# Eight value tiles opened in banks of their own, half weight tiles, and a half-sized first transfer, in a one-layer hybrid trunk on eight cores

## The chip, the cores and the metric

The kernel runs on all 8 cores of one Trainium2 chip, the same program on each; the cores exchange nothing. Core c owns the tokens c, c+8, c+16 and so on, 256 of the 2048. A run's time is that of the slowest core in device microseconds. The trace shows one execution, core by core, on the slowest of them (core 3) unless a core is named.

## The reference, cut to what matters

```python
h = rmsnorm(x, norm_attn_g)                       # x: 2048 x 1024
proj = h @ w_in                                   # dq dk dv sq sk sv, 512 columns each
dq, dk = partial_rope(dq), partial_rope(dk)
d_out = rmsnorm((softmax(dq1 dk1) - lam * softmax(dq2 dk2)) @ dv) * (1 - lambda_init)
A[t,s] = sigmoid(z[t,s]) * prod over s<j<t of (1 - sigmoid(z[t,j]));  s_out = rmsnorm(A @ sv)
x = x + concat(d_out, s_out) @ w_out
x = x + (silu(h2 @ w_gate) * (h2 @ w_up)) @ w_down   # h2 = rmsnorm(x)
return rmsnorm(x, final_norm_g)
```

Every core projects keys and values for all 2048 tokens and queries for its own 256, and then does attention, output projection and SwiGLU for its own tokens.

## The kernel before, in words

All matrix products keep close to float32 precision: each operand is split into a high part (rounded to fp32r by a ScalarE copy) and a low part (the remainder, by VectorE), and a product is three matmuls, high by high, low by high, high by low. Each engine has its instructions written in one fixed order, with semaphore waits; nothing reorders them. SP issues nearly all transfers, in order, and an issue that doesn't fit into its queue holds up what is behind it.

**Projection, start.** Tokens come in four blocks of 512; a block is eight chunks of 128 features, loaded two chunks (512 KB) at a time. A weight tile is 1024 features by 128 columns (512 KB), eight chunks. SP issues chunks 0 and 1, both halves of weight tile 0, then chunks 2 to 7. ScalarE splits chunk 0, both weight halves, then chunks 1 to 7 (`split_x`, `split_w` in `scalar`); VectorE follows in the same order. TensorE's unit 0 takes the chunks one by one, three matmuls each, and waits for the low part of each chunk, and for the low part of the second weight half ahead of chunk 4. The first chunk's split also waits for `g_attn`, a small load on ScalarE's queue.

**Projection, weights.** 40 units (one weight tile by one block, or by the core's own 256 tokens) go through 18 weight loads. Loads 0 to 3 are two half transfers, the others one (`W_HALVES`). Two raw buffers alternate, so load i waits for the low parts of load i-2.

**Values.** 32 tiles (two groups of 512 columns by 16 token tiles) of 24 matmuls each: `v_products(m, c)` is the three matmuls of tile m and chunk c. A weight chunk has to be split before its first use, and the last four chunks of group 0 get free room only when the projection has ended. The first four tiles are opened together in four PSUM banks, chunk by chunk (all four tiles on chunk 0, then on chunk 1, ...); the others follow one by one, each in the bank of the tile four before it, after `copy_v` has emptied that. The other four banks (`wide`) hold the last projection units until VectorE has scaled them.

**Handing over to attention.** Attention has steps of 128 queries by 1024 keys. In the first eight pairs' half ("sticks", steps 0 to 23) a step is: `score` on TensorE into one of two `wide` buffers, a sigmoid on ScalarE (`gate_of`), a scan on VectorE into a `product` buffer, a difference on GpSimd (`differ`) into `attn`, a transpose (`turn`) on TensorE, two copies on ScalarE, and `apply` with the values. Score i waits for scan i-2. `EARLY_STEPS = 2` scores stand between value tiles, ahead of tiles 30 and 31; all three `product` buffers lie where token blocks 2 and 3 of the projection lie, so the first scan waits for the last value tile. `load_first` puts the first attention loads between the value stores on SP: keys 0 and 1 after tile 20; keys 2 and values 0 and 1 after tile 24; queries 0 and values 2 after tile 27; queries 1 to 3 after tile 28. After the last store SP waits until all value stores have landed and loads `g_mix`, which VectorE wants ahead of step 5's scan.

Of the kernel before, what the change touches and what calls it, by code (L numbers as in the profile page):

```python
# [7 lines left out]
F32 = mybir.dt.float32  # L8
# [66 lines left out]
W_HALVES = 4  # L75
# [21 lines left out]
EARLY_STEPS = 2  # L97
# [24 lines left out]
def project_programs(nc, ctx, C, D, base):  # L122
# [67 lines left out]
    v_bank = C["turn"] + C["out_bank"]  # L190
# [4 lines left out]
    diag_made, spread, row_made = sem("diag_made"), sem("spread"), sem("row_made")  # L195
    w_loaded = [[sem(f"w_loaded{s}{half}") for half in range(2)] for s in range(2)]
# [44 lines left out]
    def sync(sp, load_first):  # L241
# [8 lines left out]
        def load_w(i):  # L250
# [5 lines left out]
            for half in range(2):  # L256
                if i >= 2:
                    sp.wait_ge(w_lo_made, 2 * (i - 2) + half + 1)
                chunks = slice(4 * half, 4 * half + 4)
                sp.dma_start(w_raw[i % 2][:, chunks, :], D["w_qk"][unit_at(W_LOAD[i][0])[0]][:, chunks, :]).then_inc(w_loaded[i % 2][half], 16)  # L260
# [40 lines left out]

        load_x(0, 0)
        load_w(0)
        for s in range(1, SUBS):
            load_x(0, s)
# [100 lines left out]
    def scalar(act, first_gate):  # L406
        def split_x(g, kc):
            if g == OWN_SEG:
                act.wait_ge(own_loaded[kc // 4], 16)
            else:  # L410
                act.wait_ge(x_loaded[kc // 2], 16 * (g + 1))
# [24 lines left out]
        def split_w(n):  # L436
# [5 lines left out]
            for half in range(2):  # L442
                chunks = slice(4 * half, 4 * half + 4)
                if n < W_HALVES or half == 0:
                    act.wait_ge(w_loaded[n % 2][half], 16 * (n // 2 + 1))
                act.activation(w_hi[w_slot(n)][:, chunks, :], w_raw[n % 2][:, chunks, :], ACT.Copy).then_inc(w_hi_made, 1)
# [29 lines left out]
        def copy_v(m):  # L476
# [6 lines left out]
            act.activation(v_out[m % 4][:], v_bank[m % 4][:], ACT.Copy, scale=C["rstd_col"][:, TILES + t:TILES + t + 1]).then_inc(v_copied, 1)  # L483
# [5 lines left out]
        split_w(0)  # L489
        split_x(0, 1)  # L490
        for kc in range(2, KC):
            split_x(0, kc)
        split_w(1)
# [44 lines left out]
    def vector(dve):  # L538
# [9 lines left out]
        def split_w(n):  # L548
            for half in range(2):
                chunks = slice(4 * half, 4 * half + 4)  # L550
                dve.wait_ge(w_hi_made, 2 * n + half + 1)
                dve.tensor_tensor(w_lo[w_slot(n)][:, chunks, :], w_raw[n % 2][:, chunks, :], w_hi[w_slot(n)][:, chunks, :].bitcast(F32),  # L552
                                  ALU.subtract).then_inc(w_lo_made, 1)
# [97 lines left out]
        for kc in range(KC):  # L651
            split_x(0, kc)
            if kc == 0:
                split_w(0)
# [36 lines left out]
    def tensor(pe, first_score):  # L691
# [39 lines left out]
        def v_products(m, c):  # L731
            group, t = divmod(m, TOK_TILES)
            b, cols = t // 4, slice(t % 4 * P, (t % 4 + 1) * P)
            if t == 0:
# [1002 lines left out]
```

## Time and profile before

| what | value |
|---|---|
| time, median of 3 runs | 802.31 us (802.03 to 804.35) |
| the profiled execution's own time | 804.5 us |
| its span (core 3) | 802.7 us |
| spans of the eight cores | 793.7 to 802.7 us |
| busy share of the span | PE 94%, PEld 82%, DVE 54%, ACT 41%, POOL 18% |
| granted TensorE clock, mean of core 3 | 0.984 |

The span runs from a core's first to its last instruction; the execution's time has 1.8 us more around it. The stages of core 3: projection to 235 us, values to 417 us, sticks to about 500 us, differential steps and output projection to 611 us, SwiGLU to the end.

### The profile page before, as it was taken

How to read it: one execution, taken by the hardware profiler on the slowest of the kernel's cores; microseconds unless marked ns; L12 is line 12 of the kernel's file. 1: busy time of each engine (PE TensorE's matmuls, PEld its weight loads, DVE VectorE, ACT ScalarE, POOL GpSimd, SP SyncE). 2: the span in 40 equal slices, each digit the busy share in tenths (PEclk: the TensorE clock that was granted, in tenths of full speed). 3: DMA queues.
4: the chain of work that ended last, by engine and by line, in shares of the span. 5: the costliest groups of instructions: out<-in, count | busy, mean ns of one | idle time of the engine just before them, and what ended most of it. 6: DMA issues, size and time to landing. Idle time of an engine off the chain costs nothing.

```text
span 802.7 us, 11339 instructions; the slowest of 8 cores (793.7 to 802.7 us)
## 1 busy us (share of the span) xinstructions
PE 757.3 (94%) x4384; PEld 662.1 (82%) x4384; DVE 432.7 (54%) x587; ACT 325.8 (41%) x569; POOL 143.5 (18%) x130
## 2 busy tenths in 40 slices
PE   4999989999998999999979999998999999999997
PEld 2878768888886888888858998777889999999996
DVE  4686776446765000200018877788555665655654
ACT  5654463111123111311125666677654534434433
POOL 1244520133311000000006565201012000000000
PEclk9999988999999999999998999999999999999999
DMA  6637357343364711139964587675362565565521
GB/s 190 184 121 224 121 204 244 113 110 145 118 204 128 248 42 51 53 89 226 251 200 112 138 201 170 136 186 214 106 210 72 192 191 202 161 197 194 167 97 52
DMA packets 63749, 125.77 MB, mean 157 GB/s; under 512 B 6704, under 2 KB 26928, under 8 KB 63568
## 3 DMA queue, kind: packets, MB, share of 16 engines
q1 hardware_dynamic: 61552, 123.49, 51.7%
q10 hardware_dynamic: 2048, 1.41, 0.6%
q8 instruction: 35, 0.57, 0.3%
q0 software_dynamic: 96, 0.14, 0.1%
q14 instruction: 18, 0.15, 0.1%
HBM read 95.24 MB, written 28.61 MB: 154 GB/s over the span
## 4 chain that ended last, share of the span: by engine, by line
PE 54%; DVE 11%; issue 5%; DMA 5%; POOL 4%; ACT 3%; SPq 3%; DVEq 0%; ACTq 0%; POOLq 0%
PE turn L742 10%; PE out L742 9%; PE out L1625 8%; PE turn L1625 8%; PE wide L1400 7%; PE out L1030 5%; PE wide L983 4%; DMA p_swapped<-p_raw 2%; PE turn L1015 2%; SPq L277 2%; POOL p_swapped L381 1%; DVE p_out L609 1%; DVE p_raw L604 1%; PE wide L1409 1%; DMA p_wraw<-in_w_qk 1%
## 5 line engine op out<-in xcount | busy, mean ns | idle before, releaser
L707 PE MATMUL wide<-p_hhi,p_whi 128*128 128x512 f32 x184 | 74.9, 407 | 13.5 <-DVE p_wlo L552 8.7
L1434 DVE TENSOR_TENSOR f_wlo<-f_wraw,f_whi 128x1024 fp32r<-128x1024 f32 x66 | 77.3, 1220 | 11.0 <-ACT f_whi L1430 11.0
L1251 POOL TENSOR_TENSOR a_attn<-a_product 128x1024 f32<-128x1024 f32 x24 | 45.4, 1893 | 200.9 <-DVE a_product L1149 200.9
L1030 PEld LDWEIGHTS out<-a_v,a_attnt 128*128 128x128 f32 x576 | 71.1, 195 | 6.5 <-issue 3.4
L707 PE MATMUL wide<-p_hhi,p_wlo 128*128 128x512 f32 x184 | 72.9, 396 | 0.0
L707 PE MATMUL wide<-p_hlo,p_whi 128*128 128x512 f32 x184 | 72.9, 396 | 0.0
L1030 PE MATMUL out<-a_v,a_attnt 128*128 128x64 f32 (+1 forms) x576 | 70.3, 276 | 2.3 <-ACT a_attnt L1079 1.2
L983 PE MATMUL wide<-a_k,a_q 128*128 128x512 f32 x192 | 59.0, 435 | 11.8 <-ACT a_probs L1071 5.8
L457 ACT ACTIVATE p_out<-p_raw 128x512 fp32r<-128x512 f32 (+1 forms) x40 | 23.2, 586 | 113.0 <-DVE p_raw L604 89.2
L1430 ACT ACTIVATE f_whi<-f_wraw 128x1024 fp32r<-128x1024 f32 x66 | 65.1, 1043 | 0.0
L707 PEld LDWEIGHTS wide<-p_hhi,p_whi 128*128 128x128 f32 x184 | 35.3, 192 | 23.4 <-DVE p_wlo L552 8.7
L742 PE MATMUL turn<-p_vhi,p_hhi 128*128 128x512 f32 x128 | 50.0, 391 | 3.4 <-DVE p_vlo L614 3.4
L1079 ACT ACTIVATE a_attnt<-turn 128x512 f32<-128x512 f32 x72 | 39.2, 597 | 32.9 <-PE turn L1015 32.9
L983 PEld LDWEIGHTS wide<-a_k,a_q 128*128 128x128 f32 x192 | 34.7, 200 | 21.2 <-issue 16.4
L1625 PE MATMUL turn<-f_h2hi,f_whi 128*128 128x256 f32 x176 | 50.0, 284 | 0.3 <-DVE f_h2lo L1515 0.3
L1625 PE MATMUL out<-f_h2hi,f_whi 128*128 128x256 f32 x176 | 49.9, 283 | 0.0
L742 PE MATMUL out<-p_vhi,p_hhi 128*128 128x512 f32 x128 | 49.8, 389 | 0.0
L742 PE MATMUL turn<-p_vhi,p_hlo 128*128 128x512 f32 x128 | 49.8, 389 | 0.0
L742 PE MATMUL turn<-p_vlo,p_hhi 128*128 128x512 f32 x128 | 49.8, 389 | 0.0
L1625 PE MATMUL out<-f_h2lo,f_whi 128*128 128x256 f32 x176 | 49.8, 283 | 0.0
L1625 PE MATMUL out<-f_h2hi,f_wlo 128*128 128x256 f32 x176 | 49.8, 283 | 0.0
L742 PE MATMUL out<-p_vhi,p_hlo 128*128 128x512 f32 x128 | 49.8, 389 | 0.0
(188 smaller groups left out, 1826.7 us busy)
## 6 DMA issues: line engine op xcount, KB each, us to landing
k_scratch<-p_out SPq DMA_DIRECT2D x32, 512.0 KB, 3.8
a_k<-k_scratch SPq DMA_DIRECT2D x32, 512.0 KB, 9.9
f_wraw<-in_w_gate SPq DMA_DIRECT2D x22, 512.0 KB, 3.5
f_wraw<-in_w_up SPq DMA_DIRECT2D x22, 512.0 KB, 5.0
f_wraw<-in_w_down SPq DMA_DIRECT2D x22, 512.0 KB, 5.0
p_xraw<-in_x_all SPq DMA_DIRECT2D x16, 512.0 KB, 5.3
v_scratch<-p_vout SPq DMA_DIRECT2D x32, 256.0 KB, 2.0
a_v<-v_scratch SPq DMA_DIRECT2D x8, 1024.0 KB, 6.7
```

Source lines behind the costliest of these rows:

```text
L277: sp.dma_start(swap_room(o)[to:to + ROT, 0:width_of(o)], raw[o % 2][source:source + ROT, 0:width_of(o)])\
L457: act.activation(out_hi[o % 2][:, 0:w], raw[o % 2][:, 0:w], ACT.Copy).then_inc(out_hi_made, 1)
L707: mm = pe.matmul(bank[o % BANKS][:, 0:w], w_part[s][:, c, :], h_part[:, c, :], start=(c == 0 and i == 0), stop=(c == KC - 1 and i == 2))
L742: mm = pe.matmul(v_bank[m % 4][:], h_part[b][:, c, cols], w_part[c][:], start=(c == 0 and i == 0), stop=(c == KC - 1 and i == 2))
L983: mm = pe.matmul(out, query, keys, start=part == 0, stop=part == 1)
L1030: mm = pe.matmul(o_bank[n % 2][:, cols], attn_t[2 * (u["u"] % 2) + half][:, j * P:(j + 1) * P], v_sb[g % V_RING][:, u["c"] * CHUNK_TILES + ...
L1079: act.activation(attn_t[2 * (u["u"] % 2) + half][:], turn_bank[half][:], ACT.Copy).then_inc(S["evacuated"], 1)
L1251: pool.tensor_tensor(attn[i % ATTN_RING][:], held[:, at_col + 1:at_col + CHUNK + 1], held[:, at_col:at_col + CHUNK], ALU.subtract)\
L1400: mm = pe.matmul(z[t][:, cols], left, right[:, cols], start=False, stop=last and i == 2)
L1430: eng.activation(w_hi[q % RING][:], w_raw[q % RING][:], ACT.Copy).then_inc(S["w_hi"], 1)
L1434: dve.tensor_tensor(w_lo[q % RING][:], w_raw[q % RING][:], w_hi[q % RING][:].bitcast(F32), ALU.subtract).then_inc(S["w_lo"], 1)
L1625: mm = pe.matmul(into, w[slot][:, chunk], h[:, c, :], start=(c == 0 and i == 0), stop=(c == KC - 1 and i == 2))
```

## The change

Five edits. (1) SP's first transfers are token chunk 0 alone, the first half of weight tile 0, and chunk 1 alone; then chunks 2 and 3, the second weight half, chunks 4 to 7. ScalarE and VectorE split the second half after chunk 2. (2) All 18 weight loads are half transfers, each waiting for its own half. (3) Eight value tiles are opened, tiles 4 to 7 in the `wide` banks; four chunks of four tiles, then four chunks of the other four, then chunks 4 and 5 of all eight, then 6 and 7. Tiles 8 to 11 use the banks of tiles 0 to 3. (4) Three scores stand between the value tiles, ahead of tiles 29, 30 and 31; the first unit's scans write a buffer of their own (`firstproduct`) and no longer wait for the last value tile, which the second unit's first scan and the first difference now do. (5) SP loads queries 0, keys 2 and queries 1 to 3 after tile 24, and all three value buffers after tile 27; value and query buffers change places in SBUF, and two FFN weight buffers with them.

```diff
-W_HALVES = 4
+W_HALVES = W_LOADS
-EARLY_STEPS = 2
+EARLY_STEPS = 3
-    v_bank = C["turn"] + C["out_bank"]
+    v_banks = C["turn"] + C["out_bank"] + bank[0:4]
+    v_bank_of = lambda m: v_banks[m if m < 8 else m % 4]
...
+        def load_w_half(i, half):
+            if i >= 2:
+                sp.wait_ge(w_lo_made, 2 * (i - 2) + half + 1)
...
-        load_x(0, 0)
-        load_w(0)
-        for s in range(1, SUBS):
+        sp.dma_start(x_raw[:, 0:1, :], D["x_all"][0][:, 0:1, :]).then_inc(first_loaded[0], 16)
+        load_w_half(0, 0)
+        sp.dma_start(x_raw[:, 1:2, :], D["x_all"][0][:, 1:2, :]).then_inc(first_loaded[1], 16)
+        load_x(0, 1)
+        load_w_half(0, 1)
+        for s in range(2, SUBS):
             load_x(0, s)
...
             if c == 0:
-                pe.wait_ge(*(row_made, SEGS) if m < 4 else (v_copied, m - 3))
-                if m in (2, 3):
-                    pe.wait_ge(scaled, UNITS - 4)
+                if m < 2:
+                    pe.wait_ge(row_made, SEGS)
+                elif m < 8:
+                    pe.wait_ge(scaled, UNITS - 4 if m < 4 else UNITS - 7 + m)
+                else:
+                    pe.wait_ge(v_copied, m - 3 if m >= 12 else m - 7)
...
-        for c in range(KC):
+        for c in range(4):
             for m in range(4):
                 v_products(m, c)
-        for m in range(4, V_TILES):
+        for m in range(4, 8):
+            for c in range(4):
+                v_products(m, c)
+        for c in (4, 5):
+            for m in range(8):
+                v_products(m, c)
+        for m in range(8):
+            for c in (6, 7):
+                v_products(m, c)
+        for m in range(8, V_TILES):
...
         if m == TOK_TILES + 8:
             for done in C["v_stored"]:
                 sp.wait_ge(done, 16 * TOK_TILES // 4)
+            load_q(sp, 0)
             load_k(sp, 2)
-            load_v(sp, 0)
-            load_v(sp, 1)
-        if m == TOK_TILES + 11:
-            load_q(sp, 0)
-            load_v(sp, 2)
-        if m == TOK_TILES + 12:
             for g in range(1, Q_RING):
                 load_q(sp, g)
+        if m == TOK_TILES + 11:
+            for g in range(V_RING):
+                load_v(sp, g)
...
+            if s["unit"] == 1 and s["opens"]:
                 dve.wait_ge(C["v_projected"], V_TILES)
...
+            if i == 0:
+                pool.wait_ge(C["v_projected"], V_TILES)
             pool.wait_ge(S["scanned"], i + 1)
```

ScalarE at the start of the program, from its first split on, before (`p_hhi` is the high part of the tokens, `p_whi` that of weights):

```order
L415 ACTIVATE p_hhi_54<-p_xraw,g_attn 128x512 [waits p_x_loaded0,p_g_loaded]
L446 ACTIVATE p_whi_82<-p_wraw_72 128x512 [waits p_w_loaded00]
L446 ACTIVATE p_whi_82<-p_wraw_72 128x512 [waits p_w_loaded01]
L415 ACTIVATE p_hhi_54<-p_xraw,g_attn 128x512 [waits p_x_loaded0]
L415 ACTIVATE p_hhi_54<-p_xraw,g_attn 128x512 [waits p_x_loaded1] x2
L415 ACTIVATE p_hhi_54<-p_xraw,g_attn 128x512 [waits p_x_loaded2] x2
```

The same place on ScalarE after the change:

```order
L426 ACTIVATE p_hhi_54<-p_xraw,g_attn 128x512 [waits p_first_loaded0,p_g_loaded]
L460 ACTIVATE p_whi_82<-p_wraw_72 128x512 [waits p_w_loaded00]
L426 ACTIVATE p_hhi_54<-p_xraw,g_attn 128x512 [waits p_first_loaded1]
L426 ACTIVATE p_hhi_54<-p_xraw,g_attn 128x512 [waits p_x_loaded1]
L460 ACTIVATE p_whi_82<-p_wraw_72 128x512 [waits p_w_loaded01]
L426 ACTIVATE p_hhi_54<-p_xraw,g_attn 128x512 [waits p_x_loaded1]
```

The second weight half has moved behind two token chunks, and chunk 3 stands behind it.

TensorE in the value stage, at the end of chunk 3 of the first four tiles, before (`turn` and `out` are the four banks, `p_vhi_92` to `p_vhi_99` the eight weight chunks, `p_hhi_54` and `p_hhi_55` the token blocks of tiles 0 to 3 and 4 to 7):

```order
L742 MATMUL out<-p_vhi_95,p_hhi_54 128x512
L742 MATMUL out<-p_vhi_95,p_hlo_58 128x512
L742 MATMUL out<-p_vlo_103,p_hhi_54 128x512
L742 MATMUL turn<-p_vhi_96,p_hhi_54 128x512 [waits p_v_lo]
L742 MATMUL turn<-p_vhi_96,p_hlo_58 128x512
L742 MATMUL turn<-p_vlo_104,p_hhi_54 128x512
```

The same place on TensorE after the change:

```order
L763 MATMUL out<-p_vhi_95,p_hhi_54 128x512
L763 MATMUL out<-p_vhi_95,p_hlo_58 128x512
L763 MATMUL out<-p_vlo_103,p_hhi_54 128x512
L763 MATMUL wide<-p_vhi_92,p_hhi_55 128x512 [waits p_scaled,p_v_lo]
L763 MATMUL wide<-p_vhi_92,p_hlo_59 128x512
L763 MATMUL wide<-p_vlo_100,p_hhi_55 128x512
```

Chunk 4 no longer follows chunk 3: tile 4 starts on chunk 0, in a bank that the projection has used.

VectorE at the opening of attention, before (`a_product_143` to `a_product_145` are the three buffers of the scans, `wide` the scores):

```order
L1138 MEMSET small 128x1 [waits a_gated]
L1142 MEMSET a_product_143 128x1 [waits p_masks_made,p_v_projected,a_dve_step]
L1142 MEMSET a_product_144 128x1 [waits a_dve_step]
L1142 MEMSET a_product_145 128x1 [waits a_dve_step]
L1149 SCALAR_TENSOR_TENSOR a_product_143<-wide,strict 128x1024 [waits a_dve_step]
L1149 SCALAR_TENSOR_TENSOR a_product_143<-wide,a_product_143,small 128x1024 [waits a_scanned,a_gated]
L1149 SCALAR_TENSOR_TENSOR a_product_144<-wide,strict 128x1024 [waits a_gated]
```

The same place on VectorE after the change:

```order
L1168 MEMSET small 128x1 [waits a_gated]
L1170 MEMSET a_firstproduct 128x1 [waits p_masks_made,a_dve_step]
L1181 SCALAR_TENSOR_TENSOR a_firstproduct<-wide,strict 128x1024 [waits a_dve_step]
L1181 SCALAR_TENSOR_TENSOR a_firstproduct<-wide,a_firstproduct,small 128x1024 [waits a_scanned,a_gated]
L1174 MEMSET a_product_143 128x1 [waits p_v_projected,a_gated]
L1174 MEMSET a_product_144 128x1 [waits a_dve_step]
L1174 MEMSET a_product_145 128x1 [waits a_dve_step]
L1181 SCALAR_TENSOR_TENSOR a_product_143<-wide,strict 128x1024 [waits a_dve_step]
```

The wait for the last value tile (`p_v_projected`) has moved from ahead of the first scan to behind the second.

## Rows read from the trace of the kernel before

**Rows 1.** All cores: span of each and mean granted clock.

```profile
core 0: 801.8 us, clock 0.985
core 3: 802.7 us, clock 0.984
```

**Rows 2.** Waits of TensorE, core 3: total us, times, longest us.

```profile
PE wide L707 <- DVE p_wlo L552: 10.5, 2, 8.7
PE wide L983 <- DVE a_product L1149: 4.2, 2, 2.9
PE turn L742 <- DVE p_vlo L614: 3.4, 2, 3.1
PE wide L983 <- issue: 1.8, 1, 1.8
```

**Rows 3.** Waits of TensorE, core 0, same columns.

```profile
PE turn L742 <- DVE p_vlo L614: 2.5, 1, 2.5
PE wide L983 <- issue: 0.3, 1, 0.3
```

**Rows 4.** Timeline of core 3, start: start, duration, engine, line [idle before <-releaser].

```profile
8.96 0.63 ACT L446 ACTIVATE p_whi<-p_wraw 128x512 fp32r<-128x512 f32 x1 [1.00 <-DMA p_wraw<-in_w_qk]
13.06 3.86 ACT L415 ACTIVATE p_hhi<-p_xraw,g_attn 128x512 fp32r<-128x512 f32 x6 [2.86 <-DMA p_xraw<-in_x_all]
13.82 4.07 DVE L545 SCALAR_TENSOR_TENSOR p_hlo<-p_xraw,g_attn,p_hhi 128x512 fp32r<-128x512 f32 x6 [2.83 <-ACT p_hhi L415]
16.07 0.63 PE L707 MATMUL wide<-p_hhi,p_whi 128*128 128x512 f32 x1
```

**Rows 5.** Timeline of TensorE, core 0, own-token units.

```profile
131.78 0.36 PE L707 MATMUL wide<-p_ownhi,p_whi 128*128 128x256 f32 x1 [1.02 <-DVE p_wlo L552]
```

**Rows 6.** Timeline of core 3, opening of the value stage.

```profile
235.37 0.39 PE L742 MATMUL turn<-p_vhi,p_hhi 128*128 128x512 f32 x1
248.78 1.29 DVE L614 TENSOR_TENSOR p_vlo<-p_vraw,p_vhi 128x512 fp32r<-128x512 f32 x2
249.52 0.50 PE L742 MATMUL turn<-p_vhi,p_hhi 128*128 128x512 f32 x1 [3.12 <-DVE p_vlo L614]
249.99 0.69 DVE L588 TENSOR_TENSOR p_raw<-wide,p_rstdrow 128x512 f32<-128x512 f32 x1
```

**Rows 7.** Chain of work that ended last, core 3: start us, us, what.

```profile
261.26 10.88 PE turn L742 x48
```

**Rows 8.** Windows of core 0: length, busy per engine (instructions), PEclk, DMA share, GB/s.

```profile
240.00:256.00 16.00, 13.53 (x53) 10.71 (x52) 10.62 (x15) 4.50 (x8) 3.77 (x3) 0.89 0.49 153
```

**Rows 9.** Timeline of core 3, opening of attention.

```profile
404.51 1.16 PE L983 MATMUL wide<-a_k,a_q 128*128 128x512 f32 x4 [1.81 <-issue]
417.94 2.29 DVE L1149 TENSOR_TENSOR_SCAN a_product<-wide,strict 128x1024 f32<-128x1024 f32 x1
420.31 1.89 POOL L1251 TENSOR_TENSOR a_attn<-a_product 128x1024 f32<-128x1024 f32 x1 [168.71 <-DVE a_product L1149]
420.37 1.17 PE L983 MATMUL wide<-a_k,a_q 128*128 128x512 f32 x4 [2.91 <-DVE a_product L1149]
430.10 1.04 PE L1015 MATMUL turn<-ident_sb,a_attn 128*128 128x128 f32 x8
430.90 1.19 PE L983 MATMUL wide<-a_k,a_q 128*128 128x512 f32 x4
431.92 1.89 PE L1030 MATMUL out<-a_v,a_attnt 128*128 128x64 f32 x16
433.65 1.04 PE L1015 MATMUL turn<-ident_sb,a_attn 128*128 128x128 f32 x8
```

**Rows 10.** Windows of core 3, same columns as rows 8.

```profile
246.00:250.00 4.00, 0.88 (x4) 0.44 (x3) 3.27 (x7) 1.67 (x3) 0.00 (x0) 1.00 0.42 161
422.00:429.00 7.00, 6.17 (x23) 5.32 (x23) 5.26 (x3) 3.37 (x5) 4.59 (x4) 0.52 0.12 44
```

**Rows 11.** Timeline of SP, core 3: issues at the end of the values.

```profile
379.58 13.03 SPq L928 DMA_DIRECT2D a_v<-v_scratch  x2
```

More of the change, by code:

```diff
@@ L195, in project_programs @@
     diag_made, spread, row_made = sem("diag_made"), sem("spread"), sem("row_made")
+    first_loaded = [sem(f"first_loaded{i}") for i in range(2)]
     w_loaded = [[sem(f"w_loaded{s}{half}") for half in range(2)] for s in range(2)]
@@ L442, in split_w, with split_w_half @@
             for half in range(2):
[L443 to L446, printed above, removed]
+                split_w_half(n, half)
+        def split_w_half(n, half):
+            chunks = slice(4 * half, 4 * half + 4)
+            if n < W_HALVES or half == 0:
+                act.wait_ge(w_loaded[n % 2][half], 16 * (n // 2 + 1))
+            act.activation(w_hi[w_slot(n)][:, chunks, :], w_raw[n % 2][:, chunks, :], ACT.Copy).then_inc(w_hi_made, 1)
         def high_out(o):
@@ L488, in scalar @@
         split_x(0, 0)
-        split_w(0)
-        split_x(0, 1)
-        for kc in range(2, KC):
+        split_w_half(0, 0)
+        for kc in range(1, KC):
             split_x(0, kc)
+            if kc == 2:
+                split_w_half(0, 1)
         split_w(1)
@@ L549, in split_w, with split_w_half @@
             for half in range(2):
[L550 to L553, printed above, removed]
+                split_w_half(n, half)
+        def split_w_half(n, half):
+            chunks = slice(4 * half, 4 * half + 4)
+            dve.wait_ge(w_hi_made, 2 * n + half + 1)
+            dve.tensor_tensor(w_lo[w_slot(n)][:, chunks, :], w_raw[n % 2][:, chunks, :], w_hi[w_slot(n)][:, chunks, :].bitcast(F32),
+                              ALU.subtract).then_inc(w_lo_made, 1)
         def variance(g):
@@ L1132, in scan @@
         def scan(s):
-            i, held, at_col = s["i"], product[s["unit"] % 3], room_of(s)
+            i, held, at_col = s["i"], product_of(s["unit"]), room_of(s)
             dve.wait_ge(S["gated"], i + 1)
@@ L1245, in differ @@
         def differ(s):
-            i, held, at_col = s["i"], product[s["unit"] % 3], s["c"] * CHUNK if s["t"] else CHUNK
+            i, held, at_col = s["i"], product_of(s["unit"]), s["c"] * CHUNK if s["t"] else CHUNK
+            if i == 0:
+                pool.wait_ge(C["v_projected"], V_TILES)
             pool.wait_ge(S["scanned"], i + 1)
```

37 lines of the change are left out of this document (21 added, 16 removed).

## The prediction

> **What bounds the kernel now.** I read the spans of all cores first: core 3 ends last with 802.7 us, core 0 0.9 us earlier [rows 1]. So a gain counts as far as both get it. The engine table has TensorE at 94% of the span, but that is an average; what an edit is worth stands in TensorE's waits, which I read next. On core 3 [rows 2] four groups belong to the places that the change touches: 10.5 us for low parts of weights, of which 8.7 us are the wait for the first matmul of all; 4.2 us for VectorE's scans at the opening of attention; 3.4 us for low parts of value weights; 1.8 us put down to "issue", ahead of a score. Core 0 has the same picture with 2.5 us for the value weights and 0.3 us of issue [rows 3]. Then I read the timeline at each of these places. Between them TensorE runs without a gap (value tiles, sticks), so there a shift passes on to the end undiminished: all waits after the opening of attention are on loads and on steps that follow TensorE's own progress.
>
> **The change part by part.** All times are those of the profiled execution on core 3.
>
> *First transfers.* Before, the second weight half is fourth in the queue in units of 256 KB (1024 KB through) and lands at 8.96 us; token chunks 2 and 3 come next (1536 KB) and land at 13.06 us [rows 4]. After, chunks 2 and 3 are through at 1280 KB, by interpolation at about 11.0 us, and the second weight half at 1536 KB, so at 13.06 us. But on ScalarE that half now stands ahead of chunk 3. So chunk 3's high part is made at 13.06 + 0.63 (the half) + 3.86 / 6 = 0.64, at 14.33 us; VectorE's low part takes 4.07 / 6 = 0.68; TensorE starts chunk 3 at about 15.2 us against 16.07 us before: 0.8 us. From there chunks 4 to 7 arrive at unchanged marks (2048 KB and on). Bounds: 0 us, if those late chunks set the pace, since the bytes to the end of the block are the same; 2.0 us, if all passes on that chunk 2 gains (13.06 - 11.0). I take 0.8, the sum at the instruction that gates.
>
> *Half weight tiles.* On core 3 the rest of its 10.5 us is one wait of 1.8 us, and there the low half stands in VectorE's queue behind the copy of the own tokens' scale row and a scaling that needs it; an earlier landing doesn't move it: 0. The price is 14 more issues on SP, which nothing on TensorE waits for in this stage. On core 0 one wait is for a load: 1.0 us ahead of an own-token unit [rows 5]. The first half may be issued one low part earlier and is half as long, so there I count 1.0 us. Bounds for core 3: 0.5 us lost (a swap held up on SP) to 1.8 us won.
>
> *Eight open tiles.* Before, the stage starts at 235.37 us, runs out of split chunks, and waits 3.1 us until 249.52 us, and once more 0.3 us [rows 6, 2]. A tile chunk is three matmuls at 10.88 / 48 = 0.227 us [rows 7], 0.68 us; four chunks of eight tiles are 32 x 0.68 = 21.8 us. So chunk 4 is wanted at 257.1 us, and its low part is made at 248.78 + 0.65 = 249.4 us: 7.7 us of cover, and the wait goes. Two waits are new. Tiles 4 to 7 need `wide` banks that VectorE has scaled: tile 7 starts at 235.37 + 10.88 + 3 x 2.72 = 254.4 us, and the last scaling ends at 249.99 + 0.69 = 250.7 us. Behind tile 7's first matmul would stand all of TensorE, but there are 3.7 us to spare. And tile 8 needs the bank of tile 0 emptied; tile 0 now ends at 235.37 + 32 x 0.68 + 16 x 0.68 + 2 x 0.68 = 269.4 us, tile 8 starts at 235.37 + 64 x 0.68 = 278.9 us, 9 us for a ScalarE copy. The matmuls are as many as before. Gain 3.4 us on core 3, 2.5 us on core 0, and core 0 has something more: its granted clock is 0.89 over 16 us there [rows 8], which is 0.11 x 16 = 1.8 us of TensorE work lost at the lower of its two levels. With no gap I expect none of that.
>
> *Opening of attention.* Before, TensorE waits 1.81 us for the first queries (the score at 404.51 us), ends the last value tile at 420.37 - 2.91 = 417.46 us, waits for the first scan, which could start only then, and reaches an even beat with the second transpose at 430.10 us; from there a step takes 433.65 - 430.10 = 3.55 us [rows 9]. After: queries 0 are asked for three tiles (72 x 0.227 = 16 us) earlier, so the 1.81 us go. A third score stands between the tiles, 1.02 us (431.92 - 430.90). So the last value tile ends at 417.46 - 1.81 + 1.02 = 416.67 us. The first unit's two scans (2.29 us each) are made under tiles 29 to 31 by then. The first difference waits on GpSimd for the end of the last tile; behind it stand only the other differences: 1.89 us and a handover of 0.1 make 418.7 us for the first transpose (0.80 us, 430.90 - 430.10), score 4 follows (1.02 us), and the apply at 420.5 us (1.82 us from transpose to apply, as in the beat) takes 1.73 us. Second transpose at 422.25 us against 430.10 us: 7.8 us. Of it 1.8 us are the query wait, so core 0, which has 0.3 us of that, gets 6.3 us. Score 6 and later ones wait for scans that still start one 2.3 us after the other against a beat of 3.55 us, so VectorE keeps up. In this estimate TensorE runs at its upper level, 2.4 GHz. Bounds: at least the query wait and part of the 4.2 us of scan waits, 4 us; at most the 7.8 us and a little for `turn` starting sooner, 9 us.
>
> What the clock does at that opening can be read two ways. On core 3 it is 0.52 from 422 to 429 us, after two waits of 4.2 us together, but 1.00 from 246 to 250 us around a wait of 3.1 us [rows 10, 2, 6]; core 0 fell there after 2.5 us [rows 3, 8]. So a gap alone doesn't decide it. The Trainium skill ("TensorE: Matmul & The Clock Gate", section "What's actually happening") says that the lower level is the default, that activity releases it, and that the monitor runs freely and doesn't restart with the kernel. That agrees with these rows; by it the wait that is left between score 3 (ended at 417.7 us) and the first transpose, 1.0 us, can still bring the drop on some cores, and the gain would be that of the first rival below.
>
> **The sum.** Core 3: 0.8 + 0 + 3.4 + 7.8 = 12.0 us, a span of 802.7 - 12.0 = 790.7 us. Core 0: 0.8 + 1.0 + 2.5 + 1.8 + 6.3 = 12.4 us, 801.8 - 12.4 = 789.4 us. Core 3 stays the last. The profiled execution took 804.5 us, 1.8 us more than its span: 792.5 us. The median of the runs is 2.2 us lower (802.31 us): 790.3 us.
>
> **The rivals.**
> 1. *The clock still drops at the opening.* For it: rows 10, and that some wait remains. Against: the wait is 1.0 us in place of 4.2. Price: 7 us at 0.52 is 7 x 0.48 = 3.4 us of work, in the sum above not counted: 793.7 us. 13%.
> 2. *The values come too late.* All three value buffers, 3 MB, are now asked for after tile 27, which ends at 404.51 - 1.81 - 2 x 5.44 = 391.8 us, so at about 393 us; SP needed 13.03 us to get two of them into its queue [rows 11]. The first apply wants values 0 at 420.5 us. At two in 13 us the first is there near 405 us even behind the queue's backlog. If the backlog of keys and queries pushes it to 425 us, 4.5 us of the 7.8 are lost: 794.8 us. 8%.
> 3. *SP is held by the value loads until after the last tile (slower).* The stores of tiles 28 to 31 stand behind those loads, `g_mix` behind the stores, and VectorE's scan of step 5, with all scans after it, behind `g_mix`. By the issue rate of rows 11, three loads hold SP from 393 for about 19.5 us to 412.5 us; the stores and `g_mix` are then as before, and it lands near 424 us, just when VectorE has ended scan 4 (three scans of 2.3 us from 417 us). Score 7 waits for scan 5 and has about 1 us to spare, so each microsecond beyond 425 us costs one. From 437 us (425 + 12.0) the kernel is slower than before. If the three issues take twice as long, SP is free at 432 us and `g_mix` lands near 443 us: 790.3 + 18 = 808.3 us. Against it: the bytes from 355 to 420 us are the same as before and only change places. 3%.
> 4. *More than the sum.* Token chunks pass on all of their 2.0 us and the own-token units of core 3 run without their wait of 1.8 us: 790.3 - 1.2 - 1.8 = 787.3 us, or a little less where the clock stays up with them. 10%.
>
> **How the numbers follow.** The forecast has 66%, with a range of its own of 788 to 792.5 us; rivals 1 and 2 together 21% and lie at 793.7 to 794.8 us, rival 3 3%, rival 4 10%. I predict 790.3 us. The range reaches over rivals 1, 2 and 4: low is 790.3 - 1.2 - 1.8 and a little clock, 786.5; high is rival 2 with the first term at 0, 795.6. A measurement of this kernel can tell about 0.3% from no change, 2.4 us. All cases but rival 3 are more than that below 802.31 us: faster 0.96, within it 0.01, slower 0.03 (rival 3 wholly, and its milder forms split between them).
>
> **What would show it.** In the changed kernel's trace: TensorE's chunk 3 at about 15.2 us on core 3, with the second weight half just ahead of it on ScalarE; no wait of TensorE for low parts of value weights, and none for a scaling at tile 7; on core 0 no drop of the clock between 240 and 256 us; no issue wait ahead of the first score; the first scan ended before the last value tile starts; from the end of that tile to the second transpose 5.6 us in place of 12.6; the clock at 1.00 through it. It is wrong if the second transpose comes over 8 us after the last tile, if VectorE waits for `g_mix`, if an apply waits for values, or if the gains of the start are gone by the beginning of the value stage.

## The result and the profile after

The changed kernel ran in 792.67 and 792.98 us, beside 802.03 to 804.35 us (three runs) for the kernel before: a ratio (changed over before) of 0.9875, with a 95% interval of 0.9837 to 0.9912. Two more runs of it (805.06 and 806.11 us, with cores of one die at a mean clock of 0.96) and one of before (815.0 us) were disturbed, and such runs are left out of all comparisons here. Two later series on other chips gave 0.9834 (0.9789 to 0.9879; 791.95 us) and 0.9857 (0.9824 to 0.9889; 793.24 us). So the gain is 9.5 to 12 us. The forecast was 790.3 us.

The profiled execution took 792.67 us with a span of 790.9 us. Spans and clocks of two cores, answering [rows 1]:

```profile
core 0: 790.9 us, clock 0.994
core 3: 782.0 us, clock 0.994
```

Core 3, the last before, is now the first, and core 0 the last. TensorE's waits on core 0 (total us, times, longest), answering [rows 3]:

```profile
PE wide L725 <- DVE p_wlo L570: 11.9, 3, 7.8
PE wide L1013 <- ACT a_probs L1101: 6.0, 8, 2.2
PE turn L1045 <- POOL a_attn L1285: 1.1, 1, 1.1
```

The waits for value weights, for the first scans and for queries [rows 2, 3] are gone. What is left at the opening is 1.1 us ahead of the first transpose; the waits for weights have even grown on this core. On core 3 the opening of attention now reads as follows, answering [rows 9] (start, duration, engine, line, idle before and its releaser):

```profile
388.41 2.29 DVE L1181 TENSOR_TENSOR_SCAN a_firstproduct<-wide,strict 128x1024 f32<-128x1024 f32 x1
393.41 2.35 DVE L1181 TENSOR_TENSOR_SCAN a_firstproduct<-wide,a_firstproduct,small 128x1024 f32<-128x1024 f32 x1 [2.71 <-ACT wide L1019]
403.95 1.07 PE L1013 MATMUL wide<-a_k,a_q 128*128 128x512 f32 x4
406.14 1.09 PE L1045 MATMUL turn<-ident_sb,a_attn 128*128 128x128 f32 x8 [1.12 <-POOL a_attn L1285]
407.04 1.16 PE L1013 MATMUL wide<-a_k,a_q 128*128 128x512 f32 x4
408.04 1.89 PE L1060 MATMUL out<-a_v,a_attnt 128*128 128x64 f32 x16
409.77 1.04 PE L1045 MATMUL turn<-ident_sb,a_attn 128*128 128x128 f32 x8
413.31 0.94 PE L1045 MATMUL turn<-ident_sb,a_attn 128*128 128x128 f32 x7
```

Both scans of the first unit are made before the last value tile ends at 404.12 us. The second transpose comes 5.65 us after that end, and the beat of 3.54 us starts at once. The clock over the same places (length, busy per engine, then PEclk, DMA share and GB/s); the first two rows are core 0, answering [rows 8], the other two core 3, answering [rows 10]:

```profile
240.00:256.00 16.00, 16.00 (x72) 13.27 (x71) 10.54 (x15) 4.50 (x8) 3.07 (x3) 1.00 0.50 160
413.00:422.00 9.00, 7.88 (x63) 7.44 (x63) 8.82 (x6) 5.20 (x7) 8.72 (x5) 1.00 0.39 113
...
404.00:411.00 7.00, 5.88 (x43) 5.16 (x42) 6.47 (x6) 4.38 (x7) 6.80 (x4) 1.00 0.40 131
413.00:420.00 7.00, 7.00 (x58) 6.64 (x57) 5.66 (x5) 4.19 (x6) 3.81 (x3) 1.00 0.85 188
```

TensorE has no gap in the value stage, and the clock stays at 1.00, its upper level of 2.4 GHz, through both places.

Since a different core ends last each time, I compare stretches, read from TensorE's timeline on each of the eight cores and averaged: the start of the third unit; from there to the first own-token unit; from that to the first value tile; the value stage to the end of its last tile (with the scores in it); from there to the first apply; and the rest. The six add up to the mean span.

| kernel | third unit | to own tokens | to values | values | to first apply | rest | mean span |
|---|---|---|---|---|---|---|---|
| before | 25.3 | 80.0 | 127.6 | 181.05 | 10.4 | 374.6 | 798.9 |
| changed, three profiles | 25.6, 25.9, 26.0 | 79.9, 80.1, 80.5 | 126.2, 125.1, 125.8 | 176.97 | 3.92 | 373.8 | 786.4 |
| 1: old first transfers | 25.2 | 81.3 | 126.6 | 176.97 | 3.92 | 374.1 | 788.1 |
| 2: whole weight tiles | 25.5 | 81.4 | 127.6 | 176.96 | 3.92 | 374.0 | 789.4 |
| 3: four open tiles | 25.6 | 79.9 | 125.0 | 182.72 | 3.92 | 374.2 | 791.3 |
| 4: old opening | 25.3 | 79.7 | 125.9 | 176.09 | 10.26 | 374.9 | 792.1 |
| 6: two early scores | 25.9 | 81.7 | 126.1 | 176.06 | 5.80 | 374.1 | 789.6 |
| 7: late first scan | 25.7 | 79.8 | 126.0 | 176.05 | 9.90 | 374.6 | 792.1 |
| 8: three more edits | 25.0 | 80.3 | 124.3 | 176.96 | 3.92 | 373.7 | 784.1 |
| 9: four more edits | 25.3 | 80.8 | 124.2 | 177.06 | 2.63 | 374.1 | 784.0 |

In the changed kernel the value stage and the opening repeat to 0.3 us on every core and in every profile; the stretches before them do not: over all profiles a single core's arrival at its own tokens lies anywhere from 102 to 112 us. So the table decides on the right half from one profile, and on the left half only where several profiles agree. Of the 12.5 us between the mean spans, the opening has 6.5, the value stage 4.1, all before it 1.2 and the rest 0.7. The one profile of before lies a little high: over the compared runs of the two later series the mean span fell by 10.9 and 10.7 us.

### The profile page after: what moved, and what is told of

Read it like the earlier page. It is cut to its first block, busy times and chain, and to the rows that moved or that the text cites. A ratio compares the mean times of both kernels' runs of the same rounds, so it can differ in the third digit from the quotient of the medians.

```text
span 790.9 us, 11355 instructions; the slowest of 8 cores (782.0 to 790.9 us)
## 1 busy us (share of the span) xinstructions
PE 750.9 (95%) x4384; PEld 657.6 (83%) x4384; DVE 431.6 (55%) x588; ACT 326.4 (41%) x569; POOL 142.7 (18%) x130
## 4 chain that ended last, share of the span: by engine, by line
PE 71%; DVE 5%; issue 3%; ACT 3%; DMA 2%; POOL 1%; ACTq 0%; DVEq 0%; POOLq 0%
PE out L763 10%; PE turn L763 10%; PE wide L725 9%; PE out L1659 8%; PE turn L1659 8%; PE wide L1434 7%; PE out L1060 5%; PE wide L1013 4%; PE out L725 4%; PE wide L763 3%; PE turn L1045 2%; PE wide L1443 1%; DVE wide L1191 1%; DVE small L1193 1%; DMA k_scratch<-p_out 1%
## 5 line engine op out<-in xcount | busy, mean ns | idle before, releaser
L725 PE MATMUL wide<-p_hhi,p_whi 128*128 128x512 f32 x184 | 75.1, 408 | 13.5 <-DVE p_wlo L570 7.8
L1060 PEld LDWEIGHTS out<-a_v,a_attnt 128*128 128x128 f32 x576 | 69.4, 192 | 7.7 <-issue 5.0
L1013 PE MATMUL wide<-a_k,a_q 128*128 128x512 f32 x192 | 56.3, 420 | 6.0 <-ACT a_probs L1101 6.0
L1659 PE MATMUL turn<-f_h2lo,f_whi 128*128 128x256 f32 x176 | 49.8, 283 | 0.0
L1659 PE MATMUL turn<-f_h2hi,f_wlo 128*128 128x256 f32 x176 | 49.8, 283 | 0.0
L1285 POOL TENSOR_TENSOR a_attn<-a_product 128x1024 f32<-128x1024 f32 x22 | 41.6, 1894 | 28.0 <-DVE a_product L1181 28.0
L1013 PEld LDWEIGHTS wide<-a_k,a_q 128*128 128x128 f32 x192 | 33.8, 194 | 14.6 <-issue 9.8
L763 PE MATMUL turn<-p_vhi,p_hhi 128*128 128x512 f32 x112 | 43.6, 389 | 0.0
L763 PE MATMUL turn<-p_vhi,p_hlo 128*128 128x512 f32 x112 | 43.6, 389 | 0.0
L763 PE MATMUL turn<-p_vlo,p_hhi 128*128 128x512 f32 x112 | 43.6, 389 | 0.0
```

The costliest lines, as they stand in the source:

```text
L725: mm = pe.matmul(bank[o % BANKS][:, 0:w], w_part[s][:, c, :], h_part[:, c, :], start=(c == 0 and i == 0), stop=(c == KC - 1 and i == 2))
L763: mm = pe.matmul(v_bank_of(m)[:], h_part[b][:, c, cols], w_part[c][:], start=(c == 0 and i == 0), stop=(c == KC - 1 and i == 2))
L1013: mm = pe.matmul(out, query, keys, start=part == 0, stop=part == 1)
L1060: mm = pe.matmul(o_bank[n % 2][:, cols], attn_t[2 * (u["u"] % 2) + half][:, j * P:(j + 1) * P], v_sb[g % V_RING][:, u["c"] * CHUNK_TILES + ...
L1285: pool.tensor_tensor(attn[i % ATTN_RING][:], held[:, at_col + 1:at_col + CHUNK + 1], held[:, at_col:at_col + CHUNK], ALU.subtract)\
L1659: mm = pe.matmul(into, w[slot][:, chunk], h[:, c, :], start=(c == 0 and i == 0), stop=(c == KC - 1 and i == 2))
```

## Experiments: one edit undone at a time

**1, old first transfers.** Chunks 0 and 1 in one transfer, then both weight halves, as before.

```diff
-        sp.dma_start(x_raw[:, 0:1, :], D["x_all"][0][:, 0:1, :]).then_inc(first_loaded[0], 16)
-        load_w_half(0, 0)
-        sp.dma_start(x_raw[:, 1:2, :], D["x_all"][0][:, 1:2, :]).then_inc(first_loaded[1], 16)
-        load_x(0, 1)
-        load_w_half(0, 1)
+        load_x(0, 0)
+        load_w(0)
...
-            if kc == 2:
-                split_w_half(0, 1)
```

> The changed kernel with the first transfers in the old order (chunks 0 and 1 in one transfer, then both weight halves, then chunks 2 and 3; the second half split right after the first). Theory: the new order gives nothing, because chunk 3 starts at 15.06 us on the mean of the eight cores before and at 15.04 us after; so chunk 3 at 15.1 us on the mean, first own-token unit at 105.4 us, time as the changed kernel's, 792.8 us within 1 us. Rival (the prediction's first term): chunk 3 0.8 us later than in the changed kernel, 793.6 us, and the first own-token unit 0.8 us later on the mean.

Ratio 0.9826 (0.9793 to 0.9859): no slower than the changed kernel. Chunk 3 started at 14.7 us on the mean, earlier than expected, and the third unit at 25.2 us. The first own-token unit came 1.1 us later than expected, in a stretch that this edit doesn't touch. Over all profiles, two with the old order and eight with the new one and the split after chunk 2, the mean starts are: chunk 2 at 13.5 and 12.5 us, chunk 3 at 14.9 and 14.7 us, chunk 4 at 16.2 us in both, the third unit at 25.3 and 25.7 us. So the new order does bring chunk 2 1.0 us earlier, but by chunk 4 nothing of it is left; the rival, the prediction's 0.8 us, falls. TensorE waits for chunk 3 on 53 of 64 core records (one core of one profile each) with the new order, and on none of 16 with the old. The reason stands in the timeline of core 0 in the changed kernel:

```profile
11.72 0.72 ACT L426 ACTIVATE p_hhi<-p_xraw,g_attn 128x512 fp32r<-128x512 f32 x1 [1.72 <-DMA p_xraw<-in_x_all]
13.41 0.63 ACT L460 ACTIVATE p_whi<-p_wraw 128x512 fp32r<-128x512 f32 x1 [0.97 <-DMA p_wraw<-in_w_qk]
13.95 2.07 ACT L426 ACTIVATE p_hhi<-p_xraw,g_attn 128x512 fp32r<-128x512 f32 x3
...
15.49 0.79 PE L725 MATMUL wide<-p_hhi,p_whi 128*128 128x512 f32 x1 [0.57 <-DVE p_hlo L560]
...
19.50 0.39 PE L725 MATMUL wide<-p_hhi,p_whi 128*128 128x512 f32 x1
```

Chunk 3 is in the same transfer as chunk 2 and has landed by 11.72 us, but ScalarE has the second weight half ahead of it and waits 0.97 us for that; so TensorE waits once more. And until 19.50 us a matmul takes 0.63 us against 0.39 from there on: TensorE is at its lower level (1.2 GHz), a chunk lasts 1.28 us, and from chunk 3 on TensorE sets the pace itself here. The first matmul of full speed comes at 18.1 us on the mean before, and at 18.1, 19.4 and 19.4 us in the three profiles of the changed kernel: no earlier.

**2, whole weight tiles.**

```diff
-W_HALVES = W_LOADS
+W_HALVES = 4
```

> The changed kernel with weight tiles from the fifth on loaded whole. Theory: half loads shorten the stretch from the first own-token unit to the first value tile by 1.4 us on the mean (127.6 before, 126.2 after), so it is 127.6 us again and the time 793.5 to 794.2 us. Rival 1: that stretch is bound by bytes on the cores that end last (core 0 has 127.0 us before and 127.7 us after), so the slowest core loses nothing: 792.8 us. Rival 2: two issues and two waits per tile hold back the stores on SP, and whole tiles are better: below 792.3 us.

Ratio 0.985 (0.9813 to 0.9886). Own tokens to values takes 127.6 us on the mean again, against 125.1 to 126.2 us: half tiles gain about 1.9 us there. In total time this is inside the intervals. The first rival is right about single cores. On core 0 of the changed kernel's first profile the stretch has not shortened (127.7 us after, 127.0 before). Its own-token units, answering [rows 5]:

```profile
128.95 0.69 DVE L570 TENSOR_TENSOR p_wlo<-p_wraw,p_whi 128x512 fp32r<-128x512 f32 x1 [1.18 <-ACT p_whi L460]
133.26 0.42 ACT L471 ACTIVATE p_out<-p_raw 128x256 fp32r<-128x256 f32 x1 [3.22 <-DMA k_scratch<-p_out]
133.58 1.13 ACT L460 ACTIVATE p_whi<-p_wraw 128x512 fp32r<-128x512 f32 x2
...
135.40 0.42 PE L725 MATMUL wide<-p_ownhi,p_whi 128*128 128x256 f32 x1 [2.39 <-DVE p_wlo L570]
```

The tile that was late before has its low half early, at 128.95 us. But the next split stands on ScalarE behind the copy of an output, that copy waits 3.22 us for a store to land, and TensorE waits 2.39 us one unit later, in place of the 1.02 us of [rows 5]. Behind that wait the clock is down to 0.51 from 135.5 to 139 us, and a matmul takes 0.42 us. From 120 to 135 us this core moves 270 GB/s with its DMA engines busy at 0.91. The store that the copy waits for let it start at 132.86 us before and at 133.26 us now. I read this as bytes setting the pace here, not the size of a tile; no run with fewer bytes shows it.

**3, four open tiles.** The value tiles as before, all else as changed.

```diff
-        for c in range(4):
+        for c in range(KC):
             for m in range(4):
                 v_products(m, c)
-        for m in range(4, 8):
...
+        for m in range(4, V_TILES):
```

> The changed kernel with four open value tiles in place of eight. Theory: the wait for low parts of value weights is back (2 to 4 us) with lost clock on some cores; the stretch from the first value tile to the end of the last is 181 us on the mean in place of 177.0, time 797 us. Rival: the half weight tiles and the new layout let the value weights land earlier, and the wait is at most 1.5 us: 794.3 us.

Ratio 0.9902 (0.9874 to 0.993), 797.9 us. The value stage is 5.75 us longer, more than the 4.1 us between before and after. The rival was half right and came out on the other side: the weights do come sooner (TensorE goes on behind its wait at 245.4 us on the mean, before at 246.8), but TensorE comes to the stage sooner still (230.5 us on the mean, before 232.9), and so waits longer. Core 2, waits and two windows:

```profile
PE turn L762 <- DVE p_vlo L632: 4.6, 1, 4.6
```

```profile
232.00:245.00 13.00, 11.16 (x50) 8.90 (x48) 6.75 (x10) 2.31 (x4) 3.09 (x2) 1.00 0.59 155
245.00:262.00 17.00, 14.25 (x53) 11.65 (x54) 7.76 (x11) 6.59 (x11) 1.28 (x1) 0.80 0.50 123
```

One wait of 4.6 us, and the clock at 0.80 over the 17 us around and behind it. With four open tiles, a good part of what half weight tiles win is paid back here. The eight open tiles don't need the half tiles in return: with whole tiles (experiment 2) the value stage is 176.96 us as well.

**4, old opening.** The attention functions and the loads ahead of it as before, two early scores.

```diff
-EARLY_STEPS = 3
+EARLY_STEPS = 2
...
-            load_q(sp, 0)
             load_k(sp, 2)
+            load_v(sp, 0)
+            load_v(sp, 1)
...
+                dve.wait_ge(C["v_projected"], V_TILES)
                 dve.wait_ge(C["masks_made"], 2)
```

> The changed kernel with the old opening of attention (two scores ahead, first scan after the last value tile, old rooms and load order). Theory: from the end of the last value tile to the second transpose 12.3 us in place of 5.66, the clock falls there to 0.5 for some us on most cores, the query wait of up to 1.8 us lies in the value stage on some cores: time 799.5 to 800.5 us. Rival: the opening is late only because the value stage was: with that cured the old one costs less, about 4 us, 796.8 us.

Ratio 0.9919 (0.9888 to 0.9949), 799.5 us. To the first apply 10.26 us in place of 3.92, with a value stage 0.9 us shorter (one score fewer) and a rest 1.1 us longer: about 6.5 us on the mean. The second transpose comes 12.05 us after the last tile on the mean. Core 4, waits for the first scans:

```profile
PE wide L1013 <- DVE a_product L1179: 4.2, 2, 2.9
```

The rival falls: the old opening costs as much behind an undisturbed value stage. The query wait did not come back; the value stage is 176.06 us on seven cores and 176.34 on one. In the kernel before it stood on four cores of eight (0.3 to 1.8 us). On core 3 the first queries had landed 0.1 us ahead of the first score there, and 1.1 us ahead of it here; in the changed kernel it is 15 us. So the new order of loads leaves that wait no room, but under the old order too it came and went by a microsecond.

## Experiments: which part of the opening

**5, the changed kernel again**, as a yardstick.

> The changed kernel itself, unedited, as the yardstick for the other runs on this chip. Theory: 12 us faster than the kernel before on the mean of the cores' spans and on the slowest one; the value stage 176.96 us and the opening 5.65 us on every core, as in its first profile. Rival: its first pair of times (10 us faster than before) is the true size, and the profile's 11.8 us was luck of which core started late; then the ratio is 0.987 to 0.988 again.

The ratio, 0.9834, is in the section on the result; the rival's 0.987 to 0.988 did not come again, but lies at the upper end of the interval. The theory's value stage and opening repeat to 0.01 us. Its 12 us hold for the slowest core (11.8 us); on the mean of the spans it is 10.9 us.

**6, two early scores.**

```diff
-EARLY_STEPS = 3
+EARLY_STEPS = 2
```

> The changed kernel with two scores ahead of the last value tile in place of three. Theory: the third score only moves from behind the last value tile to ahead of it; the value stage is 1.02 us shorter (175.94 us) and the opening as much or a little more longer, because the first transpose waits for the first difference anyway, 1.1 us of wait taken up by the score: net 0 us. Rival: the third score ahead buys a whole beat, and without it the opening takes 5.65 + 3.55 = 9.2 us: net 2.5 us slower.

Ratio 0.9899 (0.9858 to 0.994), 797.1 us: 5 us slower than experiment 5 beside it. The theory of "no change" fell, and so did the rival's size: values and opening together take 0.98 us more. On two cores the clock comes on top. Waits of core 2 and its windows:

```profile
PE wide L1013 <- DVE a_product L1181: 1.7, 1, 1.7
```

```profile
412.00:418.00 6.00, 4.11 (x22) 3.08 (x21) 3.46 (x5) 3.61 (x5) 4.76 (x3) 1.00 0.45 152
418.00:424.00 6.00, 6.00 (x29) 5.66 (x29) 4.47 (x5) 2.20 (x3) 3.90 (x3) 0.55 0.00 1
```

The one wait is 1.7 us in place of 1.1, for the third scan ahead of score 4. On cores 2 and 7 the clock then falls to 0.5 for about 7 us, on the other six it doesn't. The last stretch of the table takes 377.4 and 376.7 us on these two and 372.3 to 375.0 us on the six, so the fall costs 3 to 4 us. The time is that of the slowest of eight cores, so two are enough. But not all of the 5 us is explained: the mean span of this profile is 3.9 us above that of experiment 5, 1.3 us of it from the values on and 2.5 us ahead of them, where the kernels don't differ (over the compared runs it is 2.9 us in all). Whether those 2.5 us are scatter was not settled.

**7, late first scan**, on top of 6.

```diff
+                dve.wait_ge(C["v_projected"], V_TILES)
                 dve.wait_ge(C["masks_made"], 2)
```

> The run with two early scores, and the first scan made to wait again for the end of the last value tile (its room and the new load order stay). Theory: the early scans are the gain of the opening; VectorE's scan of 2.3 us and the second one come back behind the last value tile, the second transpose comes 11 to 12.5 us after the tile, the clock falls there on most cores, time 5 to 6 us above the changed kernel's. Rival: the new order of loads (queries, keys, values) carries most of it, the opening takes at most 8.5 us, time 2 to 3 us above.

Ratio 0.9933 (0.9907 to 0.9959), 799.5 us, 7.5 us above experiment 5 where 5 to 6 were expected: the opening loses as in experiment 4 within 0.4 us, with the new rooms and loads in place. So the new order of loads gains nothing at the opening by itself, and the early scans are the gain; early scans under the old order were not run. Core 0:

```profile
404.94 2.29 DVE L1182 TENSOR_TENSOR_SCAN a_firstproduct<-wide,strict 128x1024 f32<-128x1024 f32 x1
407.38 1.23 PE L1013 MATMUL wide<-a_k,a_q 128*128 128x512 f32 x4 [2.65 <-DVE a_firstproduct L1182]
409.83 2.05 PE L1013 MATMUL wide<-a_k,a_q 128*128 128x512 f32 x4 [1.23 <-DVE a_firstproduct L1182]
411.67 1.91 PE L1045 MATMUL turn<-ident_sb,a_attn 128*128 128x128 f32 x8
```

Two waits for scans as in [rows 2], and a score of 2.05 us and a transpose of 1.91 us, where they take 1.17 and 1.04 us at full clock.

Put together over all profiles, in the 12 us behind the last value tile the granted clock goes down to its lower level on 8 of 8 cores in each kernel with a late scan (before, 4, 7), on 2 of 8 with a wait of 1.7 us (6), and on none of 64 core records with waits of 1.1 us or less (all others).

## A version that is faster than both

**8, three more edits.** The second weight half is split after chunk 3; VectorE splits one weight tile ahead of the own tokens' scale row; the first difference gets a free room, so that it needn't wait for the last tile.

```diff
-            if kc == 2:
+            if kc == 3:
                 split_w_half(0, 1)
...
+            if o == 19:
+                split_w(SPLIT_AT[o])
             if o in ROW_AT:
                 row(ROW_AT[o])
...
-            if i == 0:
+            if i == 1:
                 pool.wait_ge(C["v_projected"], V_TILES)
```

> The changed kernel with three more edits. One: the second half of the first weight tile is split after chunk 3 on ScalarE and VectorE, not after chunk 2. Two: VectorE splits the weight tile of the unit that waits at about 124 us ahead of the own tokens' scale row, not behind it. Three: the first difference gets a room that is free under the last value tiles, and the first transpose waits only for the tiles whose banks it uses. Theory: one moves chunk 3 earlier by 0.9 us, of which nothing arrives at unit 2, since chunk 4 then waits for the half; two takes away the 1.77 us wait on every core, and own tokens to value stage goes from 125.9 to 124.2 us on the mean; three takes the 1.1 us wait ahead of the first transpose, opening 4.6 us in place of 5.65: time 2.5 to 3 us below the changed kernel's. Rival: the own-token stretch is bound by bytes (270 GB/s from 120 to 135 us on core 0), a wait for a load or a store takes the place of the 1.77 us, and only the 1 us of the opening is left.

Ratio 0.9817 (0.9762 to 0.9873), 790.2 us, 1.7 us below experiment 5 where 2.5 to 3 were expected, and with intervals that overlap. The split after chunk 3 starts that chunk at 13.8 us (14.6 to 15.0 in the changed kernel) and the third unit at 25.0 us; in experiment 9, with the same edit, it is 14.2 and 25.3 us. TensorE now waits for chunk 4 on 10 of 16 core records, as the theory had it. Perhaps half a microsecond arrives all the same, but the profiles of the other kernels scatter as widely (25.2 to 26.0 us). The reordered split gives 1.5 us on the mean; the rival shows on core 0, where a wait of 2.22 us for the next tile's low part takes the place of the 1.77 us. The third edit gives nothing, which neither theory nor rival had: the first apply still comes 3.92 us after the last tile. Core 0:

```profile
122.80 0.36 PE L727 MATMUL wide<-p_ownhi,p_whi 128*128 128x256 f32 x1 [2.22 <-DVE p_wlo L570]
...
405.61 1.07 PE L1017 MATMUL wide<-a_k,a_q 128*128 128x512 f32 x4
406.52 1.03 PE L1049 MATMUL turn<-ident_sb,a_firstattn 128*128 128x128 f32 x8
408.69 1.16 PE L1017 MATMUL wide<-a_k,a_q 128*128 128x512 f32 x4 [1.14 <-DVE a_product L1185]
```

The first transpose follows without a wait, and score 4 behind it now waits 1.14 us for the third scan, which is held until the end of the last value tile, since 32 bytes of its buffer lie in the room of the last token block.

**9, a fourth edit**: that buffer, with keys, queries and values, moved down by 32 bytes into a free pad.

```diff
+    low = base - 32
-    product = [at(f"product{s}", [P, SEQ + 8], union + 4 * (SEQ + 8) * s) for s in range(3)]
+    product = [at(f"product{s}", [P, SEQ + 8], union + 4 * (SEQ + 8) * s - (0 if s else 32)) for s in range(3)]
...
-            if s["unit"] == 1 and s["opens"]:
+            if s["unit"] == 2 and s["opens"]:
                 dve.wait_ge(C["v_projected"], V_TILES)
```

> The run with three more edits, and a fourth: the product of the second unit begins 32 bytes lower (keys, queries and values move down with it into a pad that was free), so that it lies wholly in rooms that are free under the last value tiles, and the third scan no longer waits for the end of the last value tile. Theory: in the run with three edits the wait ahead of the first transpose only changed its name (1.12 us for the first difference became 1.14 us for the third scan ahead of score 4); with both gone the first apply starts 2.8 us after the end of the last value tile in place of 3.9, and from there all is 1.1 us earlier: 2 to 2.5 us below the changed kernel with the other edits. Rival: VectorE is the bound of that opening (2.3 us a scan), a later score takes over the wait (score 5 for the fourth scan), and nothing is won at the fourth or fifth transpose.

Core 0:

```profile
406.69 1.09 PE L1018 MATMUL wide<-a_k,a_q 128*128 128x512 f32 x4
407.63 1.03 PE L1050 MATMUL turn<-ident_sb,a_firstattn 128*128 128x128 f32 x8
408.42 1.17 PE L1018 MATMUL wide<-a_k,a_q 128*128 128x512 f32 x4
409.48 1.97 PE L1065 MATMUL out<-a_v,a_attnt 128*128 128x64 f32 x16
```

No wait is left: the first apply comes 2.63 us after the last tile on every core, and the beat holds from there. The rival (a later score takes the wait over) falls. Ratio 0.9813 (0.9774 to 0.9853), 789.8 us, beside the changed kernel in the same series:

> The changed kernel itself beside the one with four more edits, for the interval. Theory: 791.5 to 793 us, the run with four more edits 2 to 2.5 us below it. Rival: the difference is within 1 us, because the slowest of eight cores is set by where the clock rises late in the first 20 us and falls in the own-token units.

Ratio 0.9857 (0.9824 to 0.9889), 793.2 us. The difference is 3.4 us, more than the 2 to 2.5 us expected, and no compared run of one kernel lies among those of the other; the rival falls. In the mean span of all compared runs it is 3.2 us (783.9 and 787.1 us): the sum of 1.3 us at the opening, 1.5 us in the own tokens and some tenths at the start.

## Why the prediction was right, and where not

*The opening of attention* was predicted at 7.8 us on core 3. Measured there: from the end of the last tile to the second transpose 5.65 us (predicted 5.6, before 12.63), and 1.81 us of query wait less 1.02 us for the third score: 7.8 us. Undoing it (4, 7) brings back 6.6 and 5.8 us on the mean; the query wait did not come back with it. The step was right, and so was its cause, the early scans.

*Eight open tiles* were under-sized: 3.4 us on core 3. The value stage fell from 182.10 to 176.96 us, 5.14 us, of which 0.8 us belong to the score and the query wait: 4.35 us. Part of what the sum missed is that a wait costs more than its idle time: the first matmul behind one takes 0.50 us in place of 0.39, and counted from start to start the two waits cost 3.9 us, not 3.4. On core 0 it was 4.8 us (4.07 us shorter, with 1.02 us of score more and 0.3 us of query wait less) against 2.5 + 1.8. Neither new wait appeared, as worked out.

*The first transfers* were wrong. The step that failed is "I take 0.8, the sum at the instruction that gates". In the first profile chunk 3 starts at 15.04 us on the mean of the cores, and before it started at 15.06; over all profiles it gains 0.2 us, and chunk 4 nothing (experiment 1). Core 3, with 16.07 us, had been one of the two late ones; after the change its chunk 3 came at 13.82 us, not at the 15.2 forecast, so one core of one execution says little here. The arrivals were mis-sized too: chunks 2 and 3 landed 0.9 us earlier on the mean of the same profiles (10.9 and 11.8 us), not 2.0. The lower bound, 0, was the true value, for another reason than given: the half tile ahead of chunk 3 and TensorE's lower clock level, not the marks of the late chunks.

*Half weight tiles* were put at 0 on core 3. They are worth 1.4 to 2.5 us on the mean of the cores in the three profiles, 1.9 us by experiment 2, and nothing on some cores: "an earlier landing doesn't move it" was true of the one wait looked at (1.77 us, still there on every core), not of the load waits that other executions have.

*The sum.* Predicted span 790.7 us, measured 790.9 us, but on another core: "core 3 stays the last" was wrong, it ended first. For core 0 the forecast was 789.4 us. It came to the values 0.9 us later than before where 1.8 us of gain had been counted (2.7 us missed) and won 0.6 us less at the opening; 0.5 us more in the value stage and 1.3 us in the rest, which no term had, made up for about half of it. Core 3 came to the values 8.2 us earlier than before, where 0.8 us had been counted, and no run ties that to an edit; on the mean of the cores and the three profiles it is 1.2 us. The prediction's sign "the gains of the start are gone by the beginning of the value stage" thus came true on core 0. That the two spans agree to 0.2 us is luck: they are those of two different cores, and the sum came out closer than its terms. The last step failed outright: taking 2.2 us off because the profiled execution of before was above the median. The profiled execution of after was not above its fellow (792.67 and 792.98 us), and 804.5 us was no high draw: before has medians of 803.8 to 805.5 us in the later series. Left out, the forecast would have been 792.5 us; the median of all twelve compared runs of the changed kernel is 792.7 us.

*The rivals.* The clock did not fall at the opening in any of the three profiles of the changed kernel, on none of 24 core records, but experiment 6 shows that rival 1 was near: with 1.7 us of wait in place of 1.1, two cores in eight have it. The Trainium skill ("TensorE: Matmul & The Clock Gate", section "What's actually happening") has activity release the upper level and a monitor that runs freely; two cores of eight falling after the same wait agrees with that. The values came in time (rival 2): no apply waits for them. SP was held for less than rival 3 had it, 10.4 us for three buffers against the 19.5 us drawn from [rows 11], and `g_mix` never holds VectorE. SP's issues on core 3:

```profile
380.75 10.41 SPq L960 DMA_DIRECT2D a_v<-v_scratch  x3
391.21 13.98 SPq L305 DMA_DIRECT2D v_scratch<-p_vout  x4
405.23 0.43 SPq L981 DMA_DIRECT2D lambdas_sb<-in_lambdas  x1
406.94 0.33 SPq L984 DMA_DIRECT2D g_mix<-in_g_mix  x1
```

What stays open is why single cores reach their own tokens up to 10 us apart. On each of the eight core records that come there after 110 us the trace shows a wait of 1.8 to 2.9 us at about 94 us for the last block's tokens, and the clock at 0.5 for 3.4 to 6.9 us from 94 to 96 us on; no run here took that wait away.

## What to carry to other kernels

Size an edit at the start of a kernel by the mean over the cores, not by the last core of one execution: which core is last there is drawn anew each time. When a wait is removed, look for the next instruction that depends on the same event (here a difference, then a scan, both on the last value tile), because a wait that only moves gains nothing; and close the gap wholly, since in experiment 6 a wait of 1.7 us in place of 1.1 was enough to bring the clock's price on two cores. Two edits on one path (a stage that starts sooner, loads that don't) have to be undone one by one, to see which of the gains stands alone.

## What was not expected of the hardware

The length of a wait alone doesn't settle whether the clock falls: at the opening of attention it fell on two cores of eight after 1.7 us and on none of 64 after 1.1 us, while core 3 of before kept 1.00 after 3.1 us [rows 6, 10]. The waits for value weights in before and experiment 3 show the same: with a longest wait of 2.0 to 5.9 us the clock fell on 12 of 13 cores, with one of 1.2 to 1.7 us on none of three. And the first 20 us run at the lower level for most of that time whatever the order of transfers; there chunk 2 started 1.0 us sooner on the mean, and chunk 4 no sooner.
